# State sums over pairs of tiles: two tiles of one direction accumulate in PSUM before VectorE adds them (8 cores, one Trainium2 chip)

## The chip, the cores and the metric

One launch runs on the 8 cores of one Trainium2 chip, each with its own slice of the work and no exchange between them. The metric is the device time in microseconds of the slowest core, as the median over the runs of one kernel. PE is TensorE, PEld its weight loads, DVE VectorE, ACT ScalarE, POOL GpSimd, SP the engine that issues most transfers.

## The reference, cut to what matters

One layer of a bidirectional hybrid of retention and mLSTM runs over 2048 latent tokens (with cached states) and 256 context tokens. Both mixers are scans in chunks whose state is a weighted sum over tokens of key times value, one per direction and head:

```
# retention, per direction d and head
s_new = s * chunk_decay + einsum('bhsd,bhse->bhde', ki * to_end, vi)
# mLSTM, per direction d and head
C_new = C * decay + einsum('bhs,bhsd,bhse->bhde', w_end, ki, vi)
n_new = nv * decay + einsum('bhs,bhsd->bhd', w_end, ki)
```

Since all decays are known from the tokens' distances and gates, a core can compute the state at the edge of its own 294 tokens as one weighted sum over all other tokens: those before its window for the forward direction, those behind it for the backward direction.

## The kernel before, in words

Each of seven cores owns 294 latent tokens, the eighth the context (`OWN`). The remaining tokens are that core's "other" tokens: 14 tiles of 128 (`TILES`), handled in 7 pairs (`PAIRS`). Every whole tile belongs to one direction; the last tile may hold the rests of both, so it is summed twice with other weights, which makes 15 sums (`VIRTUAL`). The table `tdir` holds for each sum and direction a 1 or a 0. Four programs of the kernel run one after another, with a barrier of all engines between them: `other_tokens`, `own_projection`, `attention`, `output_mlp`.

**`other_tokens`** (to about 468 us). For each pair PE works through 13 jobs (`JOBS`): gates, retention keys and values of both tiles (`rk`, `rv`), mLSTM keys (`mk`) and values (`mv`), two transposes. Each product is computed as three float32r matmuls per 128 rows of the contraction (`product`, L104 to L110). After `mk` 1 and `mk` 3 PE computes the state product of one tile: `retention_state(v)` (L514), four matmuls (L523), one per head, into one of two PSUM banks `st_ps[:, v % 2]`. DVE adds it in `add_state(v)` (L651): for each of the two directions one instruction (L657) computes state = product * tdir + state, over 128 x 512 elements; with tdir 0 it adds nothing. DVE's order is written out by hand (L738 to L799): rotate keys, weigh values, take keys, square sums, `add_state(2p)`, ..., convolution, `add_state(2p + 1)`, then the split of the next pair's activations. SP stores the retention state behind all additions (L358).

**`own_projection`** (to about 661 us). The weights of 8 blocks come in 16 pieces of 1 MB (`PIECES`); per piece SP loads the raw piece into one of two buffers (L988), ACT rounds it (L1013), POOL subtracts the rounded from the raw one (L1275), SP waits for POOL before it loads the piece after next into the same buffer. PE computes 36 units (`UNITS`), from the 13th on two per piece. DVE and ACT finish each unit: for the convolution units DVE takes three taps from PSUM (L1171, L1174), ACT computes the sigmoid (L1061), and DVE multiplies one unit later (L1192). The mLSTM states of the other tokens are summed beside this, one of the 15 per unit, from unit 20 on (`STATES`). For sum v: ACT loads the tile's keys and values back from DRAM behind its part of unit v + 19 (`load_kv`, L1019 and L1020, a ring of 3 tiles, the first three tiles earlier); DVE weighs the values at unit v + 20 (`weigh_values`, L1226); PE computes the product behind unit v + 21 (`sum_state`, L1113, matmuls L1123) into banks `st_ps[:, 2 * (v % 2)]` and the next; DVE adds at unit v + 22 (`add_state`, L1239, instruction L1246, 128 x 516 elements, twice). DVE's order within unit n is: taps of unit n, finish of unit n - 1, weighing of sum n - 20, addition of sum n - 22. PE's sum v waits for the additions of v - 2, which free its bank:

```
if v >= 2:
    pe.wait_ge(state_step, 2 * (v - 1))
```

ACT rounds piece k + 2 when its loop reaches the first unit of piece k, behind the sigmoid and the load of the unit ahead. SP stores the mLSTM state behind all additions (L998), and DVE then multiplies it with a flag (L1267). The order of the tiles is made on the host (`core_inputs`, L2111 to L2117): all whole tiles of direction 0, then all of direction 1, then the rests.

Of the kernel before, what the change touches and what calls it, by code (L numbers as in the profile page):

```python
# [24 lines left out]
P = 128  # L25
# [3 lines left out]
HD = 128  # L29
W = HEADS * HD  # L30
AUG = HD + 1
# [7 lines left out]
TILES = 2 * -(-(LAT - OWN + 2) // (2 * P))  # L39
PAIRS = TILES // 2  # L40
# [5 lines left out]
FF = 4 * D  # L46
FT = FF // P
VIRTUAL = TILES + 1
NG = 4 * HEADS
REACH = OWN + (STILES - 1) * P  # L50
BASE = (STILES - 1) * P
# [22 lines left out]
def spread_columns(pe, acc, values, ident, n):  # L74

    for c, (start, new) in enumerate(columns_of(n)):
        last = pe.matmul(acc[:, start + new.start:start + new.stop], values[:, c:c + 1].to_broadcast([P, P]), ident[:, new],  # L77
                         start=True, stop=True)
    return last


class Scope:
# [75 lines left out]
def other_tokens(nc, a, s, keep, out):  # L158
# [21 lines left out]
    with ExitStack() as ctx:  # L180
# [5 lines left out]
        vw = m.sb("vw", [P, HEADS, HD])  # L186
# [21 lines left out]
        st_ps = m.ps("st", [P, 2, HEADS, HD])  # L208
# [80 lines left out]
        def _(sp):  # L289
# [52 lines left out]
            for p in range(PAIRS):  # L342
                load_x(p + 1)
                if p == 0:
                    load_tables(0)
                if p == PAIRS - 1:
                    sp.wait_ge(*read_of(p, ("mk", 3)))
                    sp.wait_ge(roped, TILES)
                    for i in range(2):
                        sp.dma_start(own_valid[i], a["valid_own"][:, i * OH // 2:(i + 1) * OH // 2]).then_inc(own_loaded, 16)  # L350
                for t in range(2):
                    sp.wait_ge(*read_of(p, ("mv", t)))
                    sp.wait_ge(aug_ready, 1)
                    sp.dma_start(s["vml"][2 * p + t], mv).then_inc(v_stored, 16)
                    if t == 0 and p + 1 < PAIRS:
                        load_tables(p + 1)
                if p == PAIRS - 1:
                    sp.wait_ge(s_step, 2 * VIRTUAL)  # L358
                    sp.dma_start(out["ret"], state[:, :, :, :]).then_inc(keep["stored"]["ret"], 16)
                    sp.dma_start(s["sret"], state[:, :, :, :]).then_inc(s_stored, 16)  # L360
                for t in range(2):
                    sp.wait_ge(*read_of(p, ("T", t)))
                    sp.dma_start(s["kml"][2 * p + t], kml[t]).then_inc(k_stored, 16)
# [138 lines left out]
        def _(pe):  # L502
# [11 lines left out]
            def retention_state(v):  # L514

                tile = min(v, TILES - 1)
                pe.wait_ge(roped, tile + 1)
                pe.wait_ge(*read_of(tile // 2, ("rv", tile % 2)))
                if v >= 2:
                    pe.wait_ge(s_step, 2 * (v - 1))  # L520
                moving = vw_last if v == TILES else vw
                for h in range(HEADS):
                    last = pe.matmul(st_ps[:, v % 2, h, :], rk[:, h * HD:(h + 1) * HD], moving[:, h, :], start=True, stop=True)  # L523
                last.then_inc(kv_done, 1)

            pe.wait_ge(power_ready, 2)
# [57 lines left out]
        def _(dve):  # L584
# [65 lines left out]

            def add_state(v):  # L651

                dve.wait_ge(kv_done, v + 1)
                dve.wait_ge(s_step, 2 * v)
                for d in range(2):
                    dst = state[:, d, :, :]
                    dve.scalar_tensor_tensor(out=dst, in0=st_ps[:, v % 2, :, :], scalar=keep["tdir"][:, v, d:d + 1], in1=dst,  # L657
                                             op0=ALU.mult, op1=ALU.add).then_inc(s_step, 1)

            dve.memset(zero[:, :], 0.0).then_inc(zero_ready, 1)  # L660
# [172 lines left out]
def own_projection(nc, a, s, keep, out):  # L833
# [16 lines left out]
    with ExitStack() as ctx:  # L850
# [132 lines left out]
        @block.sync  # L983
        def _(sp):
            for n, (b, half) in enumerate(PIECES):
                if n >= 2:
                    sp.wait_ge(*split_of(n - 2))
                sp.dma_start(raw[:, n % 2, :, :], a["w_in"][b, :, :, half * HALF:(half + 1) * HALF]).then_inc(raw_loaded[n % 2], 16)  # L988
                if n == 0:
                    for dst, name in ((gbias, "gate_bias"), (flag, "flag"), (taps, "taps_own"), (rope, "rope_own"),  # L990
                                      (swap, "swap"), (gn, "gn"), (mask, "row_own")):
                        sp.dma_start(dst[tuple(slice(None) for _ in dst.shape)], a[name]).then_inc(const_loaded, 16)
                    sp.dma_start(col[:, FLAG:FLAG + 1], a["flag"][0:G, :]).then_inc(const_loaded, 16)
                    sp.dma_start(col[:, M0:M0 + 1], a["m0"]).then_inc(const_loaded, 16)
                    sp.dma_start(keep["sml"][:, :, :, :], a["st_ml"]).then_inc(c_loaded, 16)
            sp.wait_ge(row_dve, R_COLS)
            sp.dma_start(out["m"], col[:, M_IN:M_IN + 1]).then_inc(keep["stored"]["m"], 16)
            sp.wait_ge(state_step, 2 * VIRTUAL)  # L998
            sp.dma_start(out["ml"], keep["sml"][:, :, :, :]).then_inc(keep["stored"]["ml"], 16)
            sp.wait_ge(keep["stored"]["m"], 16)  # L1000
            sp.wait_ge(keep["stored"]["ml"], 16)
# [78 lines left out]
        def _(pe):  # L1080
# [32 lines left out]
            def sum_state(v):  # L1113

                i = min(v, TILES - 1)
                pe.wait_ge(kv_loaded[i % RING], 32 * (i // RING + 1))
                pe.wait_ge(vw_ready, v + 1)
                if v == 0:
                    pe.wait_ge(cols_read, 3)
                if v >= 2:  # L1120
                    pe.wait_ge(state_step, 2 * (v - 1))
                for h in range(HEADS):
                    last = pe.matmul(st_ps[:, 2 * (v % 2) + h // 2, h % 2 * AUG:(h % 2 + 1) * AUG], keys[:, i % RING, h * HD:(h + 1) * HD],  # L1123
                                     vw[:, v % V_RING, h, :], start=True, stop=True)
                last.then_inc(kv_done, 1)

            for n, (b, half, i) in enumerate(UNITS):
# [19 lines left out]
        def _(dve):  # L1147
# [90 lines left out]

            def add_state(v):  # L1239

                dve.wait_ge(kv_done, v + 1)
                dve.wait_ge(state_step, 2 * v)
                src = st_ps[:, 2 * (v % 2):2 * (v % 2) + 2, 0:2 * AUG]
                for d in range(2):
                    dst = keep["sml"][:, d, :, :].rearrange("p (b h) e -> p b (h e)", b=2)
                    dve.scalar_tensor_tensor(out=dst, in0=src, scalar=keep["tdir"][:, v, d:d + 1], in1=dst, op0=ALU.mult, op1=ALU.add  # L1246
                                             ).then_inc(state_step, 1)
# [841 lines left out]
def core_inputs(inputs, core):  # L2089
# [20 lines left out]
    token = np.full((TILES, P), -1)  # L2110
    direction = np.full((TILES, P), -1)  # L2111
    tile_dir = np.zeros((VIRTUAL, 2), f32)
    tile = 0
    for d in range(2):
        for n in range(len(seq_of[d]) // P):
            token[tile], direction[tile], tile_dir[tile, d] = seq_of[d][n * P:(n + 1) * P], d, 1
            tile += 1  # L2117
    rest = [tokens[len(tokens) // P * P:] for tokens in seq_of]
    if tile == TILES - 2:
        for d in range(2):  # L2120
# [146 lines left out]
```

## Time and profile before

| what | before |
|---|---|
| median of 3 runs (all: 1078.48, 1073.3, 1075.02) | 1075.02 us |
| the profiled execution | 1076.26 us |
| its span on the slowest core (core 5) | 1074.1 us |
| spans of cores 0 to 7 | 1058.4, 1069.0, 1058.6, 1070.2, 1056.3, 1074.1, 1071.6, 1053.6 us |
| busy on core 5: PE, DVE, ACT, POOL | 916.7, 578.0, 368.6, 110.8 us |

The span is the time from a core's first to its last instruction; the profiled execution's own time lies around the largest of the spans. Rows are of core 5 where nothing else is said. A row of the order in time has its start, its length, the engine, the line and operation, what it writes and reads, and in brackets how long the engine had been idle ahead of it and what ended that.

### The profile page before, as it was taken

What the parts mean: (1) busy time and instruction counts of PE and PEld (TensorE: products, weight loads), DVE (VectorE), ACT (ScalarE), POOL (GpSimd) and SP (SyncE); (2) the same over time, 40 slices, a digit from 0 to 9 for tenths busy, and PEclk for the clock granted to TensorE, in tenths of its full rate; (3) what the DMA queues carried; (4) which work ended last, traced back from release to release, by engine and by line L of the source; (5) the groups of instructions that cost most, each with busy time, mean ns of one, the idle gap of its engine ahead of it and who ended that gap; (6) DMA issues with size and microseconds to landing.
All of it is one profiled execution on the core that took longest, in us unless ns stands there. A gap on an engine that the chain in (4) does not pass through costs nothing. (4 is left out here: it accounts for less than half of the span.)

```text
span 1074.1 us, 13920 instructions; the slowest of 8 cores (1053.6 to 1074.1 us)
## 1 busy us (share of the span) xinstructions
PE 916.7 (85%) x5494; PEld 822.9 (77%) x5494; DVE 578.0 (54%) x1089; ACT 368.6 (34%) x588; POOL 110.8 (10%) x54
## 2 busy tenths in 40 slices
PE   0377899999999999648898866999979899999995
PEld 0265788888888888548887865467759799999995
DVE  3756547465656555846367753342235666774442
ACT  4341524242424242245413211531114455543330
POOL 0032000000000000006533320110000000000000
PEclk9988899999999999958989987695659899999997
DMA  8862323232223241165335634000007277455431
GB/s 246 275 214 74 88 67 85 83 89 81 83 82 97 67 127 43 36 195 189 117 99 157 151 88 134 14 1 0 2 3 277 84 229 257 157 164 163 151 113 45
DMA packets 71920, 124.21 MB, mean 116 GB/s; under 512 B 7984, under 2 KB 49712, under 8 KB 70704
## 3 DMA queue, kind: packets, MB, share of 16 engines
q1 hardware_dynamic: 53520, 102.68, 30.6%
q10 hardware_dynamic: 18336, 20.66, 6.8%
q8 instruction: 43, 0.70, 0.3%
q14 instruction: 21, 0.17, 0.1%
HBM read 113.03 MB, written 10.15 MB: 115 GB/s over the span
## 5 line engine op out<-in xcount | busy, mean ns | idle before, releaser
L107 PE MATMUL oth_acc<-oth_w,oth_hT 128*128 128x512 f32 x336 | 135.5, 403 | 2.5 <-DVE oth_w L699 2.4
L108 PE MATMUL oth_acc<-oth_w,oth_hT 128*128 128x512 f32 x336 | 132.9, 396 | 0.0
L109 PE MATMUL oth_acc<-oth_w,oth_hT 128*128 128x512 f32 x336 | 132.8, 395 | 0.0
L107 PE MATMUL mlp_acc<-mlp_yT,mlp_w 128*128 128x294 f32 x320 | 98.9, 309 | 7.1 <-DVE mlp_yT L2029 4.8
L109 PE MATMUL mlp_acc<-mlp_yT,mlp_w 128*128 128x294 f32 x320 | 97.1, 304 | 0.0
L108 PE MATMUL mlp_acc<-mlp_yT,mlp_w 128*128 128x294 f32 x320 | 97.0, 303 | 0.0
L1275 POOL TENSOR_TENSOR own_w<-own_raw,own_w 128x2048 fp32r<-128x2048 f32 x15 | 68.7, 4583 | 87.4 <-ACT own_w L1013 87.4
L107 PE MATMUL mlp_acc<-mlp_fT,mlp_w 128*128 128x294 f32 x256 | 77.0, 301 | 0.0
L107 PEld LDWEIGHTS oth_acc<-oth_w,oth_hT 128*128 128x128 f32 x336 | 64.0, 191 | 16.7 <-DVE oth_w L699 2.6
L108 PE MATMUL mlp_acc<-mlp_fT,mlp_w 128*128 128x294 f32 x256 | 76.3, 298 | 0.0
L109 PE MATMUL mlp_acc<-mlp_fT,mlp_w 128*128 128x294 f32 x256 | 76.1, 297 | 0.0
L109 PEld LDWEIGHTS oth_acc<-oth_w,oth_hT 128*128 128x128 f32 x336 | 63.5, 189 | 15.0
L108 PEld LDWEIGHTS oth_acc<-oth_w,oth_hT 128*128 128x128 f32 x336 | 63.9, 190 | 13.4
L107 PE MATMUL oth_acc<-oth_hT,oth_w 128*128 128x260 f32 x224 | 65.1, 290 | 4.8 <-POOL oth_w L828 4.8
L107 PEld LDWEIGHTS mlp_acc<-mlp_yT,mlp_w 128*128 128x128 f32 x320 | 61.9, 193 | 8.4 <-DVE mlp_w L1989 4.9
L1989 DVE TENSOR_TENSOR mlp_w<-first_raw,mlp_w 128x1024 fp32r<-128x1024 f32 x36 | 44.1, 1224 | 39.8 <-ACT mlp_w L1895 39.6
L109 PE MATMUL oth_acc<-oth_hT,oth_w 128*128 128x260 f32 x224 | 64.3, 287 | 0.0
L108 PE MATMUL oth_acc<-oth_hT,oth_w 128*128 128x260 f32 x224 | 64.3, 287 | 0.0
L1989 DVE TENSOR_TENSOR mlp_w<-mlp_raw,mlp_w 128x1024 fp32r<-128x1024 f32 x36 | 44.1, 1224 | 36.0 <-ACT mlp_w L1895 34.1
L107 PE MATMUL own_acc<-own_hT,own_w 128*128 128x296 f32 x192 | 63.2, 329 | 0.0
L108 PEld LDWEIGHTS mlp_acc<-mlp_yT,mlp_w 128*128 128x128 f32 x320 | 62.1, 194 | 0.0
L109 PEld LDWEIGHTS mlp_acc<-mlp_yT,mlp_w 128*128 128x128 f32 x320 | 62.0, 194 | 0.0
(301 smaller groups left out, 2110.5 us busy)
## 6 DMA issues: line engine op xcount, KB each, us to landing
own_raw<-in_w_in SPq DMA_DIRECT2D x16, 1024.0 KB, 6.4
first_raw<-in_w_ff SPq DMA_DIRECT2D x32, 512.0 KB, 4.1
mlp_raw<-in_w_ff SPq DMA_DIRECT2D x32, 512.0 KB, 4.0
oth_ada<-in_w_ada ACTq DMA_DIRECT2D x96, 128.0 KB, 2.3
oth_stage<-in_w_ada SPq DMA_DIRECT2D x8, 1024.0 KB, 9.9
oth_stage<-in_w_in SPq DMA_DIRECT2D x8, 1024.0 KB, 7.1
x<-in_x_other SPq DMA_DIRECT2D x7, 1040.0 KB, 8.3
mlp_ada<-in_w_ada SPq DMA_DIRECT2D x8, 512.0 KB, 5.4
```

The lines of the kernel that those rows point to most:

```text
L107: pe.matmul(acc, left(1, k), right(0, k), start=(first and k == 0), stop=False)
L108: pe.matmul(acc, left(0, k), right(1, k), start=False, stop=False)
L109: last = pe.matmul(acc, left(0, k), right(0, k), start=False, stop=(final and k == n - 1))
L1275: pool.tensor_tensor(w[:, j, 1, :, :], raw[:, n % 2, :, :], w[:, j, 0, :, :].bitcast(F32), ALU.subtract).then_inc(w_lo, 1)
L1989: dve.tensor_tensor(w[:, n % RING, 1, :, :], raw_of(n), w[:, n % RING, 0, :, :].bitcast(F32), ALU.subtract).then_inc(w_lo, 1)
```

## The change

The sums of the first 12 tiles are taken in pairs: PE accumulates both tiles' products in one PSUM bank (the first overwrites, the second adds), and DVE adds the bank once per direction after the second tile. Tiles 12 and 13 and the fifteenth sum stay single. So the two tiles of a pair must be of one direction: the host now lays the even number of whole tiles of each direction first, and an odd one behind them. The 15 sums become 9 (`SUMS`), the waits on `s_step` and `state_step` count pairs, and the two PSUM halves alternate by pair.

```diff
+SUMS = PAIRS - 1 + VIRTUAL - (TILES - 2)
...
+def sum_of(v):
+
+    return v // 2 if v < TILES - 2 else PAIRS - 1 + v - (TILES - 2)
+
+
+def sum_ends(v):
+
+    return (v % 2 == 0, v % 2 == 1) if v < TILES - 2 else (True, True)
...
-                    sp.wait_ge(s_step, 2 * VIRTUAL)
+                    sp.wait_ge(s_step, 2 * SUMS)
...
-                if v >= 2:
-                    pe.wait_ge(s_step, 2 * (v - 1))
+                g, (first, final) = sum_of(v), sum_ends(v)
+                if first and g >= 2:
+                    pe.wait_ge(s_step, 2 * (g - 1))
                 moving = vw_last if v == TILES else vw
                 for h in range(HEADS):
-                    last = pe.matmul(st_ps[:, v % 2, h, :], rk[:, h * HD:(h + 1) * HD], moving[:, h, :], start=True, stop=True)
+                    last = pe.matmul(st_ps[:, g % 2, h, :], rk[:, h * HD:(h + 1) * HD], moving[:, h, :],
+                                     start=(first and h == 0), stop=final, skip_group_check=True)
                 last.then_inc(kv_done, 1)
...
             def add_state(v):
 
+                g = sum_of(v)
+                if not sum_ends(v)[1]:
+                    return
                 dve.wait_ge(kv_done, v + 1)
-                dve.wait_ge(s_step, 2 * v)
+                dve.wait_ge(s_step, 2 * g)
                 for d in range(2):
                     dst = state[:, d, :, :]
-                    dve.scalar_tensor_tensor(out=dst, in0=st_ps[:, v % 2, :, :], scalar=keep["tdir"][:, v, d:d + 1], in1=dst,
+                    dve.scalar_tensor_tensor(out=dst, in0=st_ps[:, g % 2, :, :], scalar=keep["tdir"][:, v, d:d + 1], in1=dst,
...
-            sp.wait_ge(state_step, 2 * VIRTUAL)
+            sp.wait_ge(state_step, 2 * SUMS)
...
-                if v >= 2:
-                    pe.wait_ge(state_step, 2 * (v - 1))
+                g, (first, final) = sum_of(v), sum_ends(v)
+                if first and g >= 2:
+                    pe.wait_ge(state_step, 2 * (g - 1))
                 for h in range(HEADS):
-                    last = pe.matmul(st_ps[:, 2 * (v % 2) + h // 2, h % 2 * AUG:(h % 2 + 1) * AUG], keys[:, i % RING, h * HD:(h + 1) * HD],
-                                     vw[:, v % V_RING, h, :], start=True, stop=True)
+                    at = st_ps[:, 2 * (g % 2) + h // 2, h % 2 * AUG:(h % 2 + 1) * AUG]
+
+                    last = pe.matmul(at, keys[:, i % RING, h * HD:(h + 1) * HD], vw[:, v % V_RING, h, :],
+                                     start=(first and h % 2 == 0), stop=final, skip_group_check=True)
                 last.then_inc(kv_done, 1)
...
             def add_state(v):
 
+                g = sum_of(v)
+                if not sum_ends(v)[1]:
+                    return
                 dve.wait_ge(kv_done, v + 1)
-                dve.wait_ge(state_step, 2 * v)
-                src = st_ps[:, 2 * (v % 2):2 * (v % 2) + 2, 0:2 * AUG]
+                dve.wait_ge(state_step, 2 * g)
+                src = st_ps[:, 2 * (g % 2):2 * (g % 2) + 2, 0:2 * AUG]
...
+    whole = [len(tokens) // P for tokens in seq_of]
+    paired = [(d, n) for d in range(2) for n in range(whole[d] // 2 * 2)]
+    single = [(d, whole[d] - 1) for d in range(2) if whole[d] % 2]
     tile = 0
-    for d in range(2):
-        for n in range(len(seq_of[d]) // P):
-            token[tile], direction[tile], tile_dir[tile, d] = seq_of[d][n * P:(n + 1) * P], d, 1
-            tile += 1
+    for d, n in paired + single:
+        token[tile], direction[tile], tile_dir[tile, d] = seq_of[d][n * P:(n + 1) * P], d, 1
+        tile += 1
```

## Rows read from the trace of the kernel before

**Rows 1.** The list of cores: span and mean granted clock.
```profile
core 4: 1056.3 us, clock 0.912
core 5: 1074.1 us, clock 0.904
```

**Rows 2.** Stretches, core 5: length, busy PE, PEld, DVE, ACT, POOL, granted clock, DMA.
```profile
250.00:300.00 50.00, 49.32 (x290) 43.26 (x289) 29.70 (x72) 17.14 (x27) 0.85 (x1) 1.00 0.28 88
560.00:600.00 40.00, 33.97 (x235) 32.77 (x233) 32.64 (x47) 10.97 (x13) 17.47 (x4) 0.96 0.50 150
```

**Rows 3.** PE's waits from 250 to 300 us: total, times, longest.
```profile
PE oth_acc L107 <- DVE oth_hT L611: 0.7, 1, 0.7
```

**Rows 4.** The two states' additions and the second state's matmuls: ns min/median/max.
```profile
L657 DVE SCALAR_TENSOR_TENSOR oth_state<-oth_st,tdir,oth_state x30: 737/742/748, 99.7 to 457.6; 128x512 f32<-128x512 f32 x30
L1246 DVE SCALAR_TENSOR_TENSOR sml<-own_st,tdir,sml x30: 739/745/754, 583.7 to 657.2; 128x516 f32<-128x516 f32 x30
L1123 PE MATMUL own_st<-own_vw,x x120: 271/275/552, 574.4 to 656.2; 128*128 128x129 f32 x120
```

**Rows 5.** The page's costliest groups: a product's first and third matmul.
```profile
L107 PE MATMUL oth_acc<-oth_w,oth_hT 128*128 128x512 f32 x336 | 135.5, 403 | 2.5 <-DVE oth_w L699 2.4
L109 PE MATMUL oth_acc<-oth_w,oth_hT 128*128 128x512 f32 x336 | 132.8, 395 | 0.0
```

**Rows 6.** Order in time on PE, 585 to 629 us: the state sums.
```profile
585.23 2.02 PE L1123 MATMUL own_st<-own_vw,x 128*128 128x129 f32 x8 [2.29 <-DVE sml L1246]
591.06 1.05 PE L1123 MATMUL own_st<-own_vw,x 128*128 128x129 f32 x8
596.70 1.13 PE L1123 MATMUL own_st<-own_vw,x 128*128 128x129 f32 x8 [1.32 <-DVE sml L1246]
600.95 1.06 PE L1123 MATMUL own_st<-own_vw,x 128*128 128x129 f32 x8
608.36 1.31 PE L1123 MATMUL own_st<-own_vw,x 128*128 128x129 f32 x8 [3.07 <-DVE sml L1246]
...
628.00 2.06 PE L1123 MATMUL own_st<-own_vw,x 128*128 128x129 f32 x8 [9.52 <-DVE sml L1246]
```

**Rows 7.** Order in time on DVE, 602 to 627 us.
```profile
602.71 3.56 DVE L1192 SCALAR_TENSOR_TENSOR km<-own_pre,own_sig 128x294 f32<-128x294 f32 x1
606.20 0.68 DVE L1226 TENSOR_TENSOR own_vw<-own_values,own_wcol 128x516 f32<-128x516 f32 x1
606.80 1.41 DVE L1246 SCALAR_TENSOR_TENSOR sml<-own_st,tdir,sml 128x516 f32<-128x516 f32 x2
608.13 0.51 DVE L1171 TENSOR_SCALAR own_pre<-own_acc,own_taps 128x294 f32<-128x294 f32 x1
...
622.27 4.25 DVE L1226 TENSOR_TENSOR own_vw<-own_values,own_wcol 128x516 f32<-128x516 f32 x1 [9.84 <-DMA own_values<-mlstm_values]
626.45 1.41 DVE L1246 SCALAR_TENSOR_TENSOR sml<-own_st,tdir,sml 128x516 f32<-128x516 f32 x2
```

**Rows 8.** Order in time on ACT and POOL: rounding and subtraction of weight pieces.
```profile
589.71 4.59 POOL L1275 TENSOR_TENSOR own_w<-own_raw,own_w 128x2048 fp32r<-128x2048 f32 x1 [6.88 <-ACT own_w L1013]
599.37 1.92 ACT L1013 ACTIVATE own_w<-own_raw 128x2048 fp32r<-128x2048 f32 x1 [0.72 <-DVE own_vw L1226]
601.36 4.59 POOL L1275 TENSOR_TENSOR own_w<-own_raw,own_w 128x2048 fp32r<-128x2048 f32 x1 [7.07 <-ACT own_w L1013]
...
621.48 4.49 POOL L1275 TENSOR_TENSOR own_w<-own_raw,own_w 128x2048 fp32r<-128x2048 f32 x1 [1.38 <-ACT own_w L1013]
```

**Rows 9.** Core 5, 600 to 611 us: last weight load's issue; loads' KB, us to landing.
```profile
605.98 0.54 SPq L988 DMA_DIRECT2D own_raw<-in_w_in  x1
own_raw<-in_w_in SPq DMA_DIRECT2D x1, 1024.0 KB, 11.8
own_values<-mlstm_values ACTq DMA_DIRECT2D x1, 258.0 KB, 12.0
```

**Rows 10.** The last weight load on core 4, then on core 3: KB, us to landing.
```profile
own_raw<-in_w_in SPq DMA_DIRECT2D x1, 1024.0 KB, 8.3
own_raw<-in_w_in SPq DMA_DIRECT2D x1, 1024.0 KB, 17.0
```

More of the change, by code:

```diff
@@ L79, in spread_columns, with first_of @@
     return last
+def sum_of(v):
+    return v // 2 if v < TILES - 2 else PAIRS - 1 + v - (TILES - 2)
+def sum_ends(v):
+    return (v % 2 == 0, v % 2 == 1) if v < TILES - 2 else (True, True)
+def first_of(g):
+    return 2 * g if g < PAIRS - 1 else TILES - 2 + g - (PAIRS - 1)
 class Scope:
```

## The prediction

> **What bounds the kernel now.** First I read the list of cores, because the metric is the slowest one: core 5 takes 1074.1 us, core 4 takes 1056.3 [rows 1]. A share of busy time over the whole span does not say what DVE work is worth, so I read the table of stretches next [rows 2]. In the stage of the other tokens PE is busy 49.32 of 50 us, with DVE at 29.70; in the stage of the own tokens, from 560 to 600 us, PE has 33.97 of 40 us and DVE 32.64. The same edit meets two stages with different limits.
>
> *Other tokens.* In a stretch of 50 us, PE waits once, for 0.7 us, for the residual of the activations (L611), not for a sum [rows 3]; the other pairs from the second on show the same.
>
> *Own tokens.* Here the order in time of PE, DVE, ACT and POOL must be read side by side. PE waits ahead of its state sums (L1123) four times, for 2.29, 1.32, 3.07 and 9.52 us, each ended by DVE's addition L1246 [rows 6]. Behind the first three is a ring. POOL subtracts a weight piece from 601.36 to 605.95 [rows 8]. Meanwhile DVE's L1192 lasts 3.56 us and ends at 606.27. Then DVE weighs the values (606.20), does two additions (606.80) and starts the convolution of the next unit (608.13) [rows 7]. ACT's sigmoid waits for that convolution, ACT's rounding of the next weight piece stands behind the sigmoid in its queue (the rounding of this turn: 599.37), and POOL waits for the rounding. One turn is 11.65 us (POOL at 589.71 and at 601.36) [rows 8]; two units and two state sums of PE at full clock take 2 x 4.25 = 8.5 us (596.70 to 600.95) [rows 6]. So PE is not the bound there; the ring is, and the two additions for an even tile lie in it.
>
> The Trainium skill, "SBUF — State Buffer", section "Who interferes with whom", says that a VectorE instruction with two SBUF inputs and a GpSimd instruction that reads SBUF exclude each other for a whole instruction, whoever issues first, and that a VectorE instruction with at most one SBUF input is not held up. By that rule the trace agrees: L1192 and L1226, which read SBUF twice, stretch to 3.56 and 4.25 us under POOL [rows 7], and the additions, with one input from PSUM, stay within 739 to 754 ns [rows 4].
>
> **The change, part by part.**
> 1. *Additions.* 15 sums become 9 in each stage, so 30 instructions become 18: 12 x 742 ns = 8.9 us of DVE go in the first stage, 12 x 745 ns = 8.9 us in the second [rows 4]. The removed ones are those of tiles 0, 2, ... 10; tiles 12 and 13 and the fifteenth sum keep theirs, so both stages' last additions, and the stores that SP holds back for them, stay.
> 2. *First stage.* Worth 0: DVE idles more, under a PE that is busy 49.3 of 50 us [rows 2]. The last pair, where DVE bounds the end of the stage, keeps its three sums. With that cover gone, 8.9 us would be the most to gain; I take 0, as no row shows PE waiting for an addition there.
> 3. *PE's matmuls.* As many as before, 120 a stage, now accumulating where they overwrote. The nearest rows are L107, whose first matmul in a group overwrites, at 403 ns, and L109, which always accumulates, at 395 [rows 5]: at most 8 ns either way, 120 x 8 = 1 us a stage, and not more on PE than beside it. I take 0, as the row that only accumulates is no slower.
> 4. *Waits.* Before, PE's sum for tile v waited for the addition of v-2, which DVE does right after it weighs tile v. Now an even tile waits for the pair before last and an odd one for none, so PE follows the weighing itself. DVE's wait for PE at an odd tile is the old one, and no queue gets a new wait: SP's two waits for all sums only count to 18 instead of 30.
> 5. *The ring, three turns.* In each, the convolution starts 1.33 us earlier behind the weighing (606.80 to 608.13, where the additions stand) [rows 7]; the two turns ahead show the same 1.3. All that hangs on the ring (sigmoid, rounding, POOL, the weight load that SP issues after POOL) moves with it: -1.33, -2.66, -3.99 us. A turn becomes 10.3 us, still above PE's 8.5. PE's sum at 608.36 starts at about 604.3.
> 6. *The clock.* From 585.23, after a wait of 2.29 us, to the next sum at 591.06 are 5.83 us, against 4.25 behind the wait of 1.32: in the first the granted clock is at its lower level (1.2 GHz) for some 3 us [rows 6]. The wait of 2.29 falls to about 0.95, so these 1.58 us should go too. In the ring that is worth 0, since PE has 10.3 - 8.5 = 1.8 us to spare per turn; if PE bound, it would be 2 x 1.6 = 3.2 us with the wait of 3.07.
> 7. *The fourth wait, 9.52 us.* DVE waits for the values of tile 8 until 622.27; then L1226 lasts 4.25 us, to 626.52 [rows 7], under POOL's last subtraction (621.48 to 625.97) [rows 8]; then come the additions, then PE at 628.00. SP issued the last weight load at 605.98, behind POOL's 605.95, and it took 11.8 us [rows 9]. It now goes out 2.66 us earlier, at 603.3, lands at 615.1, ACT rounds it in 1.9 us, and POOL works from 617.1 to 621.7. PE's unit that ACT's queue also waits for ended at 628.00 - 9.52 = 618.5 and ends at 614.5 or earlier now, so the load binds. The values of tile 8 landed 622.27 - 605.98 = 16.3 us behind the weight load's issue; with the same 16.3 they land at 619.6, under POOL. The weighing ends at 622.4, and there PE starts instead of at 628.00.
> 8. *Behind it.* The fourth wait is the stage's last one on a sum; the last additions, the store of the state, the barrier, attention and the MLP keep their lengths.
>
> **Sum.** -5.6 us (628.0 to 622.4): 4.0 from the ring, 1.33 from the additions at the fourth wait, 0.3 from POOL's nearer end. The profiled execution took 1076.26 us around its span of 1074.1; less 5.6 that is 1070.7. It stands 1.24 above the median of the runs, 1075.02, so the forecast for the median is 1069.4 us, -0.52%. About 0.5% (5.4 us) is what a measurement of this kernel can tell from no change.
>
> **Bounds of the unknown cost.** It is when tile 8's values land. If they land no earlier than before, at 622.27, POOL is done and PE starts at 623.1: -4.9. Earlier than 617.1, ahead of POOL's last subtraction, is rival (a); later than 622.3 are (b) and (c). I take -5.6, since 16.3 us are what core 5 showed. The case's own range, with 1 us for the spread of the runs, is 1067.5 to 1071.5.
>
> **Rivals.**
> (a) *The late loads get shorter.* On core 4 the last weight load took 8.3 us, 3.5 less than core 5's 11.8 [rows 9, 10]. If the shift brings core 5 to this, the weight load lands at 611.6, ACT rounds it once PE's unit is done (613 to 614.5), POOL starts its last subtraction at about 616, and tile 8's values land at 619.6 - 3.5 = 616.1. PE starts between 616.9 and 621.2: -7 to -11 us, 1063 to 1068. For it: core 4 runs the same program 17.8 us faster. Against: what makes the loads slow is not in core 5's own order.
> By the skill's rule above, whoever issues first keeps the pair, so this case splits in two: the weighing ahead of POOL, or behind it.
> (b) *The loads take part of it back.* A turn of 10.3 us asks for the same bytes in less time. If the values take 2.7 to 6 us more than 16.3, they land at 622.3 to 625.6 and PE starts 0.8 later: -1.6 to -4.9, 1070 to 1073.4.
> (c) *Slower.* The same wait beyond its point: the change loses from where tile 8's values land after 627.2, 23.9 us behind the weight load's issue against 16.3. The last weight load on core 3 took 17.0 us, 5.2 more than on core 5 [rows 10]; twice that on top of 16.3 lands them at 630.0, and PE starts at 630.8: +2.8, 1077.8. Against: it needs more than any load shown.
> (d) *It does nothing.* The ring is closed by something that I read as cover, a weight load that lands late in each turn: 1074 to 1076. Against: POOL at 601.36 waits for ACT, and ACT's rounding before it is released by DVE, not by a load [rows 8].
>
> **Chances.** Forecast 0.52, (a) 0.22, (b) 0.15, (c) 0.04, (d) 0.07. The range for 8 in 10 holds the forecast's case and most of (a) and (b): 1062.5 to 1073.5. Faster by over 0.5% means below 1069.6: half of the forecast's case and (a), 0.49. Slower by over 0.5% means above 1080.4: 0.03, for a load 2.6 us later still than in (c) and for what I have not named. Within: 0.48.
>
> **What would show it.** Right: L657 and L1246 with 18 instructions each at the old length; the stage of other tokens unchanged to 0.5 us; POOL's turns 10.3 us apart; PE's first waits at about 0.95, 1.6 and 1.9 us and ended by the weighing L1226, with no low clock behind the first; the fourth wait's end 5.6 us earlier and all after it shifted by as much. Wrong: turns still 11.65 us apart (the additions were not in the ring); no waits ahead of PE's sums (PE binds, and step 6 counts); the values of tile 8 more than 2.7 us later behind the weight load than 16.3 (b or c), or 3 us sooner (a); any change ahead of 560 us.

## The result and the profile after

Beside the kernel before on the same chip, the changed kernel took 1072.47 us against 1076.9 (medians of 20 executions each): a ratio of 0.9961, 95% interval 0.9946 to 0.9976, or -4.2 us with an interval from -5.8 to -2.6. Timed again on another chip the ratio was 0.9948 (0.9924 to 0.9973), -5.6 us. The forecast was -0.52%, -5.6 us. Ratios and their intervals, here and below, leave out the slow executions, in which the cores of one die show a lower granted clock, while the medians in us take all in.

In absolute time 1072.47 lies above the forecast of 1069.4 and above the range of its own case (1067.5 to 1071.5), inside the range for 8 in 10 (1062.5 to 1073.5). Part of that distance is the yardstick: the forecast counted from 1075.02, the median of 3 executions, and the kernel before took 1076.9 beside the changed one.

The list of cores, changed kernel: core 3 is the slowest now, core 5 (the slowest before) is 16 us ahead of it. Which core is the slowest changes from one execution to the next: among the executions of the changed kernel that the ratio is taken from, seven different cores were.

```profile
core 3: 1067.7 us, clock 0.907
core 4: 1066.4 us, clock 0.908
core 5: 1051.6 us, clock 0.917
```

All rows of this section are of core 3. First the two stretches, with the columns of [rows 2]:

```profile
250.00:300.00 50.00, 49.31 (x290) 43.26 (x289) 27.89 (x69) 17.14 (x27) 0.85 (x1) 1.00 0.28 84
560.00:600.00 40.00, 35.10 (x257) 33.97 (x256) 33.49 (x47) 12.67 (x14) 18.75 (x5) 1.00 0.51 159
```

In the stage of the other tokens DVE has 1.8 us less to do in 50 and PE is as busy as it was. In the other stretch PE does more in the same time, and its mean granted clock is 1.00 where it was 0.96 [rows 2].

The additions and the matmuls, in ns (min/median/max), as in [rows 4]:

```profile
L678 DVE SCALAR_TENSOR_TENSOR oth_state<-oth_st,tdir,oth_state x18: 741/744/749, 121.7 to 457.7; 128x512 f32<-128x512 f32 x18
L1273 DVE SCALAR_TENSOR_TENSOR sml<-own_st,tdir,sml x18: 743/748/755, 585.6 to 651.2; 128x516 f32<-128x516 f32 x18
L1147 PE MATMUL own_st<-own_vw,x x120: 271/275/554, 573.8 to 650.2; 128*128 128x129 f32 x120
```

The order in time on PE, the state sums from tile 0 to tile 9 (before: [rows 6]):

```profile
573.77 1.13 PE L1147 MATMUL own_st<-own_vw,x 128*128 128x129 f32 x8 [1.46 <-issue]
578.02 1.06 PE L1147 MATMUL own_st<-own_vw,x 128*128 128x129 f32 x8
583.31 1.13 PE L1147 MATMUL own_st<-own_vw,x 128*128 128x129 f32 x8 [0.96 <-DVE own_vw L1250]
587.56 1.06 PE L1147 MATMUL own_st<-own_vw,x 128*128 128x129 f32 x8
593.42 1.13 PE L1147 MATMUL own_st<-own_vw,x 128*128 128x129 f32 x8 [1.52 <-issue]
597.66 1.06 PE L1147 MATMUL own_st<-own_vw,x 128*128 128x129 f32 x8
603.74 1.13 PE L1147 MATMUL own_st<-own_vw,x 128*128 128x129 f32 x8 [1.74 <-issue]
607.97 1.06 PE L1147 MATMUL own_st<-own_vw,x 128*128 128x129 f32 x8
622.64 2.06 PE L1147 MATMUL own_st<-own_vw,x 128*128 128x129 f32 x8 [10.33 <-issue]
628.55 1.05 PE L1147 MATMUL own_st<-own_vw,x 128*128 128x129 f32 x8
```

The waits are 0.96, 1.52 and 1.74 us where they were 2.29, 1.32 and 3.07. Behind the first, the next sum follows after 4.25 us instead of 5.83: the lower level of the clock is gone there. The fourth wait is still there, 10.33 us. Behind it the next sum takes 5.91 us, as behind the first wait of before.

The order in time on DVE around sums 6 and 8 (before: [rows 7]):

```profile
599.42 3.61 DVE L1216 SCALAR_TENSOR_TENSOR km<-own_pre,own_sig 128x294 f32<-128x294 f32 x1
602.96 0.68 DVE L1250 TENSOR_TENSOR own_vw<-own_values,own_wcol 128x516 f32<-128x516 f32 x1
603.57 0.51 DVE L1195 TENSOR_SCALAR own_pre<-own_acc,own_taps 128x294 f32<-128x294 f32 x1
...
618.65 3.89 DVE L1250 TENSOR_TENSOR own_vw<-own_values,own_wcol 128x516 f32<-128x516 f32 x1 [10.78 <-DMA own_values<-mlstm_values]
```

L1250 is the weighing (before: L1226) and ends at 603.64; PE starts at 603.74, and the convolution L1195 follows the weighing at once, 0.61 us behind its start; before it was 1.93 (606.20 to 608.13) [rows 7]. Where PE's row says "issue", the order in time has to be read: at 593.42 and 603.74 the weighing has just ended.

POOL's subtractions and ACT's last rounding (before: [rows 8]):

```profile
577.65 4.59 POOL L1302 TENSOR_TENSOR own_w<-own_raw,own_w 128x2048 fp32r<-128x2048 f32 x1 [5.78 <-ACT own_w L1034]
587.80 4.59 POOL L1302 TENSOR_TENSOR own_w<-own_raw,own_w 128x2048 fp32r<-128x2048 f32 x1 [5.57 <-ACT own_w L1034]
598.13 4.58 POOL L1302 TENSOR_TENSOR own_w<-own_raw,own_w 128x2048 fp32r<-128x2048 f32 x1 [5.74 <-ACT own_w L1034]
608.27 4.59 POOL L1302 TENSOR_TENSOR own_w<-own_raw,own_w 128x2048 fp32r<-128x2048 f32 x1 [5.55 <-ACT own_w L1034]
617.49 4.49 POOL L1302 TENSOR_TENSOR own_w<-own_raw,own_w 128x2048 fp32r<-128x2048 f32 x1 [4.64 <-ACT own_w L1034]
...
615.51 1.91 ACT L1034 ACTIVATE own_w<-own_raw 128x2048 fp32r<-128x2048 f32 x1 [2.74 <-DMA own_raw<-in_w_in]
```

Turns of 10.15, 10.33 and 10.14 us. On core 5 before they were 11.48, 11.65 and 14.16: the third was longer than the other two, and the prediction did not look at it. Its rows, of the kernel before:

```profile
610.29 3.14 ACTq L1020 DMA_DIRECT2D own_values<-mlstm_values  x1
613.53 1.91 ACT L1013 ACTIVATE own_w<-own_raw 128x2048 fp32r<-128x2048 f32 x1 [3.23 <-issue]
615.52 4.57 POOL L1275 TENSOR_TENSOR own_w<-own_raw,own_w 128x2048 fp32r<-128x2048 f32 x1 [9.57 <-ACT own_w L1013]
```

ACT spent 3.14 us on issuing the load of tile 8's values, where such an issue takes 0.33 to 0.45 us elsewhere, and the rounding stood behind it. Six of the eight cores of that execution had no such issue ahead of this rounding, and their third turn is 11.47 to 11.49 us.

The last rounding is released by the weight load, and the weighing of tile 8 runs under POOL's last subtraction, for 3.89 us instead of 0.68.

The queue of SP around the last weight load, and the two transfers (KB, us to landing; before: [rows 9]):

```profile
602.74 0.54 SPq L1009 DMA_DIRECT2D own_raw<-in_w_in  x1
603.33 0.68 SPq L1018 DMA_DIRECT2D out_m<-own_col  x1
...
own_raw<-in_w_in SPq DMA_DIRECT2D x1, 1024.0 KB, 12.7
out_m<-own_col SPq DMA_DIRECT2D x1, 0.2 KB, 14.7
```

The second row was in the trace of before too, 0.59 us behind the weight load of 605.98, and the prediction did not look at it either: SP stores m, one column of 64 rows with 4 bytes each, right behind the last weight load. 0.2 KB take 14.7 us to land.

**A table over the cores.** Absolute times differ by up to 8 us between cores, so I count from each core's own first state sum (tile 0), which is the column "sum 0"; "last" is the fifteenth sum. Worked out from the order of time of all eight cores, medians over the cores, in us; "load" is the range over the cores of the last weight load's landing behind its issue, "values" that of the start of tile 8's weighing behind the same issue:

```
kernel            sum 0   sum 2  sum 4  sum 6  sum 8 (largest)  last   load      values
before            571.0   10.88  22.36  34.02  49.45 (53.7)     76.53  5.8-17.0  12.6-18.1
after             570.9    9.56  19.66  29.98  44.70 (49.2)     72.33  5.9-15.8  11.4-17.4
after, 2nd time   569.7    9.56  19.66  29.99  47.00 (47.8)     74.15  5.9-11.7  11.1-15.6
own stage only    571.5    9.56  19.66  30.00  43.91 (48.4)     71.38  5.7-13.4  11.0-15.7
other stage only  571.4   10.89  22.36  34.01  49.04 (53.7)     76.85  6.3-13.7  10.7-16.3
even time back    570.8    9.57  20.83  32.35  49.08 (50.5)     77.05  5.7-11.9  11.8-15.5
odd time back     570.6    9.56  19.66  30.01  44.52 (47.4)     71.97  5.8-16.8  11.6-17.6
m late            570.4    9.55  19.66  29.99  39.75 (39.8)     64.89  5.7-7.3   7.2-8.8
m late, before    570.4   10.88  22.35  34.00  45.08 (45.1)     70.50  5.8-7.4   7.2-8.8
8 rows of m       570.9    9.56  19.66  29.99  39.75 (39.8)     64.90  5.8-6.8   7.1-8.5
```

Up to sum 6 the eight cores of a kernel agree within 0.1 us, but for one core of "odd time back" (30.49 at sum 6), and the change is worth 1.32, 2.70 and 4.04 us there. At sum 8 they spread over 8 us, and the last weight load spreads with them.

### The profile page after: what moved, and what is told of

Read it like the earlier page. It is cut to its first block and busy times, and to the rows that moved or that the text cites. A ratio compares the mean times of both kernels' runs of the same rounds, so it can differ in the third digit from the quotient of the medians.

```text
span 1067.7 us, 13884 instructions; the slowest of 8 cores (1050.0 to 1067.7 us)
## 1 busy us (share of the span) xinstructions
PE 910.2 (85%) x5494; PEld 816.4 (76%) x5494; DVE 563.9 (53%) x1065; ACT 368.4 (35%) x588; POOL 110.6 (10%) x54
## 3 DMA queue, kind: packets, MB, share of 16 engines
HBM read 113.03 MB, written 10.15 MB: 115 GB/s over the span
## 5 line engine op out<-in xcount | busy, mean ns | idle before, releaser
L123 PE MATMUL oth_acc<-oth_hT,oth_w 128*128 128x260 f32 x224 | 63.9, 285 | 3.5 <-POOL oth_w L849 3.1
L125 PE MATMUL oth_acc<-oth_hT,oth_w 128*128 128x260 f32 x224 | 63.2, 282 | 0.0
L124 PE MATMUL oth_acc<-oth_hT,oth_w 128*128 128x260 f32 x224 | 63.2, 282 | 0.0
```

Of the source, the lines that this page charges most:

```text
L123: pe.matmul(acc, left(1, k), right(0, k), start=(first and k == 0), stop=False)
L124: pe.matmul(acc, left(0, k), right(1, k), start=False, stop=False)
L125: last = pe.matmul(acc, left(0, k), right(0, k), start=False, stop=(final and k == n - 1))
```

## Experiments

**The change in one stage alone.** The own stage's part alone, with the functions of the other tokens as before:

```diff
 def other_tokens(...):
-    g, (first, final) = sum_of(v), sum_ends(v)
-    if first and g >= 2:
-        pe.wait_ge(s_step, 2 * (g - 1))
+    if v >= 2:
+        pe.wait_ge(s_step, 2 * (v - 1))
...
```

> Pairs in the stage of the own tokens alone; the stage of the other tokens is that of before, with the new order of tiles. Theory (the additions for even tiles lie in a ring of DVE, ACT and POOL of the own-token stage): all of the change's gain, ratio about 0.996 to the kernel before, POOL's turns near 10.2 us instead of 11.65. Rival (the gain comes from DVE's relief in the stage of the other tokens, or from the order of the tiles): ratio 1.000 and turns of 11.65.

Measured: 0.9928 (0.9910 to 0.9947); waits and turns as in the full change (10.17, 10.34, 10.15). This is more than the 0.996 expected, and more than the full change gave on other chips (0.9961 and 0.9948), though the intervals overlap a little. In its profile sum 8 came earlier than in both profiles of the full change (43.91 us against 44.70 and 47.00); why stays open.

The other stage's part alone, with `own_projection` as before:

> Pairs in the stage of the other tokens alone. Theory: 12 x 0.74 = 8.9 us of DVE less under a PE that is busy 99%, so nothing: ratio 1.000, POOL's turns 11.65 us, that stage's end within 0.5 us of before. Rival (DVE's relief there counts): ratio 0.996 or lower.

Measured: 0.9983 (0.9965 to 1.0001); turns 11.49, 11.65, 11.48, the sums where they were before. By the times alone up to 3.8 us could still lie in the first stage. The traces are sharper: from the first to the last state matmul of that stage PE takes 342.9 us before, 343.3 with this part and 342.9 with the full change (medians over the cores). So the effect seen in the traces lies in the own stage, and the first stage's 12 removed additions are worth nothing that can be told from 0. Both versions have the new order of tiles, and with it alone (the other stage's part) the turns are those of before, so the order is not the cause.

**DVE's time given back, at even or at odd tiles.** The changed kernel, with two instructions of 674 ns for each even (then: each odd) tile, which read the constant ones and write to scratch; the state sums are untouched.

```diff
             def add_state(v):
                 g = sum_of(v)
+                if v < TILES - 2 and v % 2 == 0:
+                    for d in range(2):
+                        dve.tensor_reduce(idle[:, v, d, :], <ones, 128x4x128>, AX_X, ALU.add)
                 if not sum_ends(v)[1]:
                     return
```

> The changed kernel, and in the own-token stage DVE spends two instructions of about 0.75 us each on scratch where the even tiles' additions were; nobody waits for them. It separates DVE's time from PE's wait for the addition. Theory (DVE's time is in the ring): POOL's turns are back at 11.65 us, most of the gain is lost, 4 of 5.3 us; ratio 0.998 to 1.001 to the kernel before. Rival (PE's wait on the addition was what cost): the gain stays, ratio 0.996, turns near 10.2 us.

> As the run with scratch work at the even tiles, but at the odd tiles, ahead of their additions. The same DVE time is added. Theory: at the odd tiles DVE has slack (it waits next for PE's unit or under POOL's subtraction), so turns stay near 10.2 us and the ratio at 0.996 to 0.997. Rival (any DVE time in this part counts, whatever its place): turns of 11.65 us, ratio 1.000.

DVE and POOL with the time back at even tiles, core 3:

```profile
603.43 0.68 DVE L1251 TENSOR_TENSOR own_vw<-own_values,own_wcol 128x516 f32<-128x516 f32 x1
604.04 1.27 DVE L1269 TENSOR_REDUCE own_idle<-ones 128x4 f32<-128x512 f32 x2
605.23 0.51 DVE L1196 TENSOR_SCALAR own_pre<-own_acc,own_taps 128x294 f32<-128x294 f32 x1
...
575.80 4.58 POOL L1306 TENSOR_TENSOR own_w<-own_raw,own_w 128x2048 fp32r<-128x2048 f32 x1 [5.78 <-ACT own_w L1035]
587.12 4.58 POOL L1306 TENSOR_TENSOR own_w<-own_raw,own_w 128x2048 fp32r<-128x2048 f32 x1 [6.75 <-ACT own_w L1035]
598.63 4.55 POOL L1306 TENSOR_TENSOR own_w<-own_raw,own_w 128x2048 fp32r<-128x2048 f32 x1 [6.93 <-ACT own_w L1035]
```

The scratch pair puts the convolution back by 1.19 us (604.04 to 605.23), and the turns are 11.32 and 11.51 on this core, 1.17 and 1.18 more than the changed kernel's: DVE's time behind the even weighing passes into the turn one for one. At odd tiles the same pair leaves the turns at 10.17, 10.34 and 10.15 (medians over the cores). This is the ring of step 5, shown from both sides.

The rival of that run, PE's own wait for the additions, is real too, but it counts once and not per turn: with the time back at even tiles sum 2 still comes at 9.57 us and not at 10.88, because PE follows the weighing itself (step 4). Of the 4.04 us at sum 6 that part makes 1.3, and the two turns of the ring ahead of it the other 2.7. The third turn shows behind sum 6: POOL's three turns together fell from 34.6 to 30.6 us (medians over the cores).

The times alone would not have shown it. The even version was at 0.9958 (0.9939 to 0.9977), outside the 0.998 to 1.001 expected, and the odd one at 0.9941 (0.9921 to 0.9962), where 0.996 to 0.997 was expected; the two intervals overlap. The sums of the even version stand 1.7 us ahead of the kernel before at sum 6 and 0.4 at sum 8 (medians over the cores), so its -0.4% is more than its turns explain. By the largest value over the cores sum 8 is 3.2 us ahead, as its last weight loads came in at 5.7 to 11.9 us in that execution, against 17.0 at the longest before. Whether that holds over many executions was not tested.

**The store of m behind all weighings.** Two kernels: the changed one and the one before, each with a single wait ahead of that store.

```diff
             sp.wait_ge(row_dve, R_COLS)
+            sp.wait_ge(vw_ready, VIRTUAL)
             sp.dma_start(out["m"], col[:, M_IN:M_IN + 1])...
```

> The changed kernel with one store moved: the 64 stabiliser values (0.2 KB, 64 rows of 4 bytes), which SP issues right behind the last weight load, go out only after DVE has weighed all tiles. Theory A (this store of small rows is what makes the last weight load take 8 to 17 us instead of 6, and the values of tile 8 up to 13): both fall to 6 and 3 to 4 us, PE's fourth wait to under 3 us on all cores, 5 to 9 us off the slowest core, ratio 0.985 to 0.992. Rival B (the loads are late because all cores load at once, and more so in a shorter turn): the landings stay at 8 to 17 us, ratio as the changed kernel's, 0.996.

> The same move of the store in the kernel before. Theory A: the last weight load takes 6 us, the fourth wait shrinks from 2.5 to 9.5 to about 3 us, ratio 0.989 to 0.995. Rival B: ratio 1.000.

> The changed kernel once more, as the yardstick for the runs beside it. Ratio 0.993 to 0.998 to the kernel before; POOL's turns 10.2 us; PE's fourth wait between 2 and 11 us, by core.

Measured beside each other on one chip: the changed kernel 0.9948 (0.9924 to 0.9973), with the store late 0.9875 (0.9841 to 0.9908), the kernel before with the store late 0.9931 (0.9907 to 0.9955). All three lie in the ranges given, and the intervals of the changed kernel with and without the late store do not overlap. The changed kernel with the late store, PE on core 3 (sums 6 to 9):

```profile
601.09 1.13 PE L1148 MATMUL own_st<-own_vw,x 128*128 128x129 f32 x8 [1.75 <-issue]
605.34 1.05 PE L1148 MATMUL own_st<-own_vw,x 128*128 128x129 f32 x8
610.86 1.13 PE L1148 MATMUL own_st<-own_vw,x 128*128 128x129 f32 x8 [1.19 <-issue]
615.12 1.05 PE L1148 MATMUL own_st<-own_vw,x 128*128 128x129 f32 x8
```

The fourth wait is 1.19 us where it was 10.33, and the sum behind it follows at full clock (4.26 us). It is the same on all eight cores: fourth waits of 1.17 to 1.20 us, sum 8 at 39.74 to 39.78. In the changed kernel's two profiles it is 2.3 to 10.6 us. The scatter between the cores was the store's. How the DMA engines did in the 12.8 us behind the last weight load's issue: columns as in [rows 2], and the last two are the DMA engines' busy share and GB/s. First the changed kernel,

```profile
602.70:608.70 6.00, 4.96 (x39) 4.99 (x40) 5.10 (x10) 2.76 (x3) 0.45 (x2) 1.00 0.92 169
608.70:615.50 6.80, 3.61 (x27) 3.37 (x26) 0.00 (x0) 0.42 (x1) 4.16 (x1) 1.00 0.71 134
```

then with the store late:

```profile
600.10:606.10 6.00, 5.01 (x39) 5.04 (x40) 5.05 (x10) 2.79 (x3) 0.48 (x1) 1.00 0.58 175
606.10:612.90 6.80, 5.61 (x43) 5.39 (x42) 4.06 (x5) 2.33 (x2) 4.34 (x2) 1.00 0.72 234
```

With the store beside the load, the DMA engines are busy for 92% of the first 6 us and move no more (169 GB/s) than they move at 58% without it; over the whole stretch 1.92 MB go through instead of 2.64. So the store makes the transfers beside it slow, rather than taking a place in SP's queue: its own issue takes 0.68 us. The values of tile 8, which ACT issues, are late as well: on core 3 they take 12.9 us from their issue (605.72) beside the store and 5.7 (603.07) without it. The Trainium skill, "DMA: Bandwidth & Descriptors", section "Issuing engines are not separate DMA queues", says that transfers issued by different engines run on the same 16 DMA engines and interleave. By that rule the trace agrees: tile 8's weighing starts 7.2 to 8.8 us behind the last weight load's issue with the store away, 11.4 to 17.4 with it.

There is a second way in which the store costs time: ACT's issues. With the store in its place, 19 of the 56 profiled cores have an issue of keys or values that takes over 1 us, up to 6.1; with it late, or cut to 8 rows, none of 24 has one over 0.6. Where such an issue stands ahead of a rounding, POOL's third turn grows with it: to 12.6 to 15.8 us on 12 of the 56 cores (core 5 before, 14.16, is one). So the late store explains the long third turn as well as the fourth wait.

**Fewer rows in the same place, and the store elsewhere.** Two more versions of the changed kernel: 8 of the 64 rows stay behind the last weight load, the other 56 go late; or the whole store goes behind the load of piece 13, two loads earlier.

```diff
-            sp.dma_start(out["m"], col[:, M_IN:M_IN + 1])...
+            sp.dma_start(out["m"][0:8, :], col[0:8, M_IN:M_IN + 1])...
+            sp.wait_ge(vw_ready, VIRTUAL)
+            sp.dma_start(out["m"][8:G, :], col[8:G, M_IN:M_IN + 1])...
```

> The changed kernel, with only 8 of the 64 rows of m stored behind the last weight load; the other 56 go once all tiles are weighed. Theory A1, the delay comes from the number of rows (each a write of 4 bytes): with 8 rows the last weight load lands 6 to 8 us behind its issue on nearly all cores, the fourth wait is 1.2 to 2.5 us, and the ratio to the kernel before is 0.986 to 0.990, near the 0.9875 of the store moved whole. Theory A2, it comes from a small store as such (one wait for its first write, whatever the rows): the last load takes 8 to 16 us on half of the cores or more, as in the changed kernel, the fourth wait is 2.5 to 9 us, and the ratio is 0.994 to 0.996.

Measured: 0.9904 (0.9882 to 0.9927), a little above the range given (0.986 to 0.990). The trace is that of the late store: last weight load 5.8 to 6.8 us and fourth wait 1.17 to 1.20 us on all eight cores. The delay needs the many rows (or what grows with them, as the number of DMA engines that write), not just a store in that place.

```diff
             for n, (b, half) in enumerate(PIECES):
                 ...
+                if n == 13:
+                    sp.wait_ge(row_dve, R_COLS)
+                    sp.dma_start(out["m"], col[:, M_IN:M_IN + 1])...
```

> The changed kernel, with the whole store of m issued right behind the weight load of piece 13, two loads ahead of the last. Theory A, the store delays the loads that are under way beside it, wherever it stands: the load of piece 13 takes 8 to 16 us on half of the cores or more where it took 6 to 7, the last load 6 to 8 us; the ring has room for about 10.8 us between a load's issue and its rounding, so that one turn becomes 1 to 5 us longer on the cores with the longest load and the ratio lies between 0.988 and 0.994. Rival B, only the last load is sensitive (it runs together with what the end of the stage asks for): the load of piece 13 stays at 6 to 7 us, all turns at 10.1 to 10.3, the fourth wait at 1.2, and the ratio is that of the store moved to the end, 0.9875.

Measured: the two executions that count, 1070.51 and 1076.13 us, against 1072.2 for the kernel before on the same chip. That is too few for an interval, but neither shows the gain that was expected (0.988 to 0.994) or the 0.9875 of the rival. The trace decides. Core 4 of that kernel: POOL's order in time, and behind the line of dots the two transfers issued at 580.7 and 581.3 us:

```profile
576.04 4.60 POOL L1303 TENSOR_TENSOR own_w<-own_raw,own_w 128x2048 fp32r<-128x2048 f32 x1 [5.78 <-ACT own_w L1035]
586.20 4.50 POOL L1303 TENSOR_TENSOR own_w<-own_raw,own_w 128x2048 fp32r<-128x2048 f32 x1 [5.56 <-ACT own_w L1035]
603.13 4.49 POOL L1303 TENSOR_TENSOR own_w<-own_raw,own_w 128x2048 fp32r<-128x2048 f32 x1 [12.44 <-ACT own_w L1035]
619.94 4.58 POOL L1303 TENSOR_TENSOR own_w<-own_raw,own_w 128x2048 fp32r<-128x2048 f32 x1 [12.31 <-ACT own_w L1035]
...
own_raw<-in_w_in SPq DMA_DIRECT2D x1, 1024.0 KB, 11.9
out_m<-own_col SPq DMA_DIRECT2D x1, 0.2 KB, 15.0
```

The delay moved with the store: the load of piece 13 took 8.2 to 13.3 us on five cores, that of piece 14, issued 10 us later, took 8.6 to 12.2 on all eight (the expectation had only piece 13 late), and the last one 5.9 to 8.2. Turns grew by it on every core, the longest of a core to between 11.2 and 16.9 us, up to 6.7 more than in the changed kernel (1 to 5 were expected). So the last load is not special: the place of the store decides which load pays.

## Why the prediction came out as it did

- **Step 1, additions.** 18 instructions in each stage, at 744 and 748 ns. As put.
- **Step 2, first stage worth 0.** Borne out by the other stage's part alone: its interval takes in 1, and the stage's length moved by 0.4 us; DVE fell from 29.70 to 27.89 us in the stretch and PE stayed at 49.31.
- **Step 3, PE's matmuls.** 271/275/554 ns against 271/275/552 [rows 4]. No price.
- **Step 4, waits.** The first wait is ended by the weighing, by PE's own row; at the next two the weighing ends 0.1 us ahead. No new wait.
- **Step 5, the ring.** Forecast -1.33, -2.66, -3.99 us; measured -1.32, -2.70, -4.04 at PE's sums, of which 1.3 each time is PE following the weighing (step 4) and the rest the turns completed by then. The time given back at even and at odd tiles shows the cause. One reading was incomplete: core 5's third turn before was 14.16 us and not 11.65, through ACT's slow issue. The forecast did not rest on it, as POOL's last subtraction waited there for PE's unit, through ACT's queue.
- **Step 6, the clock.** 5.83 us became 4.25 and the granted clock of the stretch 1.00. Waits of 0.96, 1.52, 1.74 where 0.95, 1.6, 1.9 stood. That it is worth 0 in the ring follows from the turns, which moved by the additions' 1.33 and nothing more.
- **Step 7, the fourth wait.** This is the step that missed. Its mechanism held in each link on core 3, a core other than the one it was written for: the load lands (602.74 + 12.7 = 615.4), ACT rounds at 615.51, POOL starts at 617.49, the values arrive under it at 618.65, the weighing ends at 622.54 and PE starts at 622.64; the text had 615.1, 617.1, 619.6 and 622.4. Counted from the core's own first sum, the end of the wait moved from 53.65 (core 5 before) to 48.87: -4.8, against -5.6. The mis-sized term is the load's length, held at 11.8 us, which was 12.7 here. And behind it stands an error: I wrote against rival (a) that what makes the loads slow is not in core 5's own order. It is. SP's next instruction behind the load, the store of 64 rows, makes both the load and the values late and can hold up ACT's issues, by a length that differs from core to core and from one execution to the next (the load took 5.7 to 17.0 us over all profiled cores with the store in its place; core 5 had 11.8 before and 5.9 after). The bounds of that step were taken from rows of that scatter without asking for its source.
- **Step 8, behind it.** The prediction had all that follows shift by the same 5.6 us. By the medians 27.1 us from sum 8 to the last sum before, 27.6 after; no gain of the change there. With the store late it is 25.1: a long fourth wait also costs the low clock behind it, which I had counted nowhere.

So the size came out near for two reasons of different quality, and the second is luck. The part that was worked out from rows, 4.0 us of the ring, stands to 0.1 us on every core. The last 1.6 us of the sum rode on a wait whose cause was not known; by the cores' medians sum 8 moved by 4.75 us in one profile and 2.45 in the other, by the largest value of each 4.5 and 5.8. The forecast of -5.6 us lies at the edge of one interval of the ratio (-2.6 to -5.8 us) and in the middle of the other (-2.9 to -8.2); the runs can't say which is nearer. By the prediction's own measure of 0.5% the first ratio is no clear change and the second stands at the line; it gave no clear change 0.48 and faster 0.49.

Of the rivals, what (a) describes happened on the very core of the forecast: core 5's last load shortened by 5.9 us, and its sum 8, counted from its first sum, came 11.5 us earlier. The time of the kernel did not follow, because core 3, with a load of 12.7 us, was then the slowest. A longer load, as in (b), came on core 4, from 8.3 to 15.8 us; the mark set for (b), values over 19.0 us behind the issue, was reached on no core (17.4 at most). Neither is an effect of the change, since short and long loads occur in the kernel before too. (c) would have needed a longer load than any seen. (d) is excluded by the turns.

**What the change is worth without the store in its way.** Between the two kernels with the late store, sum 8 moves from 45.08 to 39.75, 5.33 us or four times 1.33, the last sum by 5.6, and the ratio of their ratios is 0.9875 / 0.9931 = 0.9944. With intervals of 0.002 to 0.003 to either side on both ratios, the times alone can't tell 4.0 from 5.3 us; the traces can. So the fourth 1.33 us is given too once the load lets it. The version with both, 0.9875 or -13 us, beats both kernels, and by the middle values over half of it comes from a line that the change did not touch.

## What to carry to other kernels

Work taken off an engine is worth its time only where it stands in the loop that closes the stage: find that loop in the order of time, and count how often it turns. Where a wait is ended by a transfer whose length scatters from core to core, look at everything that was issued beside the transfer, the smallest store included, before its length goes into a sum. Compare cores from a common event of their own (here the first state sum); the slowest core of one execution need not be that of the next, nor have the same loads.

## What the runs showed of the hardware

A store of 64 rows with 4 bytes each, issued 0.6 us behind a load of 1 MB, lands 9.6 to 16.9 us after its issue (the kernel before and both profiles of the changed one) and makes loads under way beside it up to three times as long: the 1 MB load takes 5.7 to 7.4 us on the 24 profiled cores that have no such store beside it or one of 8 rows, and 5.7 to 17.0 on the 56 that have it. With the store two loads earlier, the last load takes 5.9 to 8.2 us. The store can also stretch the issuing of other loads on ACT, from 0.45 us to as much as 6.1. The length of the disturbance is not the same on two cores, nor twice on one. Which part of the transfer's path is held was not found out: the rows show only that the DMA engines are busy (92%) while they move no more. The Trainium skill, "DMA: Bandwidth & Descriptors", section "Why small descriptors are slow (HBM only)", puts a fixed overhead of about 3 cycles on each packet. Measured against that, the disturbance is of another size: 56 rows more are the whole difference between loads of 5.8 to 6.8 us and of up to 15.8.
